# Row vectors of two chunked scans: replicated to 128 partitions by DMA instead of by one-row matrix products

**Profiler page.** How to read it: one execution, slowest core, us unless ns; L and a number is a source line. 1 busy time by engine, 2 the same in 40 slices (tenths; PEclk the granted TensorE clock), 3 DMA queues, 4 the chain that set the end, 5 groups by cost and what they waited for, 6 DMA issues and landing times.

```text
span 1444.4 us, 15359 instructions
## 1 busy us (share of the span) xinstructions
PE 1323.1 (92%) x6320; PEld 984.7 (68%) x6320; DVE 537.3 (37%) x1018; ACT 236.5 (16%) x332; POOL 154.9 (11%) x201
## 2 busy tenths in 40 slices
PE   5999899999999999999999999999999959999920
PEld 2788688877877888888888867777668734444410
DVE  0627414563535020003554543341245363111138
ACT  1122111121111010002322222220000111111110
POOL 1000004880000000000000011101000011000042
PEclk9999999999999999999999999999999959999965
DMA  9612211110433221211101165538471535999741
GB/s 389 240 59 88 65 59 35 58 60 30 162 115 146 74 101 59 88 59 59 59 29 59 50 214 176 175 116 286 173 301 76 207 136 176 348 359 346 292 147 68
DMA packets 31556, 207.24 MB, mean 143 GB/s; under 512 B 3737, under 2 KB 4089, under 8 KB 17273
## 3 DMA queue, kind: packets, MB, share of 16 engines
q1 hardware_dynamic: 17616, 148.98, 28.1%
q0 software_dynamic: 13872, 57.30, 11.4%
HBM read 174.63 MB, written 32.00 MB: 143 GB/s over the span
## 4 chain that ended last, share of the span: by engine, by line
PE 85%; DMA 6%; DVE 6%; ACT 1%; issue 1%; POOL 0%; SPq 0%; DVEq 0%; ACTq 0%; POOLq 0%
PE PS L600 55%; PE PS L1123 6%; PE PS L1035 4%; PE PS L1141 3%; DMA proj<-in_wexp 3%; PE PS L629 2%; PE PS L716 1%; PE PS L982 1%; DMA proj<-in_wstream 1%; PE PS L920 1%; PE PS L726 1%; DMA ring<-in_wexp 1%; PE PS L755 1%; PE PS L910 1%; PE PS L1114 1%
## 5 line engine op out<-in xcount | busy, mean ns | idle before, releaser
L600 PE MATMUL PS<-uT,ring 128*128 128x272 f32 x2688 | 635.9, 395 | 6.9 <-ACT proj L1242 6.6
L600 PEld LDWEIGHTS PS<-uT,ring 128*128 128x128 f32 x2688 | 507.1, 190 | 123.5 <-issue 14.4
L600 PE MATMUL PS<-proj,ring 128*128 128x272 f32 x768 | 181.6, 394 | 0.0
L600 PEld LDWEIGHTS PS<-proj,ring 128*128 128x128 f32 x768 | 144.6, 190 | 32.4 <-issue 2.8
L1123 PE MATMUL PS<-proj,work 128*128 128x512 f32 x160 | 70.8, 595 | 2.9 <-DMA proj<-in_wexp 2.9
L1035 PE MATMUL PS<-ring,merged 128*128 128x256 f32 x256 | 59.4, 391 | 0.0
L1035 PEld LDWEIGHTS PS<-ring,merged 128*128 128x128 f32 x256 | 49.5, 196 | 8.5 <-issue 1.6
L1123 PEld LDWEIGHTS PS<-proj,work 128*128 128x128 f32 x160 | 29.6, 190 | 37.4 <-issue 36.7
L1753 DVE TENSOR_TENSOR work<-PS,tg 128x512 f32<-128x512 f32 x8 | 5.5, 692 | 121.2 <-PE PS L878 121.0
L2054 DVE TENSOR_TENSOR work<-work,PS 128x256 f32<-128x256 f32 x16 | 6.7, 421 | 110.7 <-ACT work L1445 110.7
L1123 PE MATMUL PS<-ring,work 128*128 128x512 f32 x96 | 44.2, 615 | 2.0 <-DMA ring<-in_wexp 2.0
(11 more groups left out here) (431 smaller groups left out, 1384.2 us busy)
## 6 DMA issues: line engine op xcount, KB each, us to landing
ring<-in_wstream SPq DMA_DIRECT2D x79, 1024.0 KB, 5.1
proj<-in_wexp SPq DMA_DIRECT2D x10, 3072.0 KB, 13.4
ring<-in_wexp SPq DMA_DIRECT2D x6, 3072.0 KB, 11.9
expert_rows<-proj SPq DMA_DIRECT2D x16, 512.0 KB, 12.7
proj<-in_caug POOLq DMA_DIRECT2D x10, 514.0 KB, 6.0
out_cm_s<-proj POOLq DMA_DIRECT2D x10, 514.0 KB, 4.5
proj<-in_wstream SPq DMA_DIRECT2D x4, 1024.0 KB, 16.0
expert_rows<-proj POOLq DMA_DIRECT2D x1, 4096.0 KB, 14.1
```

The costliest lines, as they stand in the source:

```text
L600: last = mm(acc(mi)[:, h, :], wblk(b % RING, kt, mi), rhs[:, kt, h * HALF:(h + 1) * HALF], start=kt == 0, stop=kt == KT - 1)
```

**Old kernel.**

- median of 3 runs: 1447.35 us (1445.74 to 1449.72)
- the profiled execution: its time: 1446.17 us
- its span (first to last instruction): 1444.4 us
- mean granted TensorE clock: 0.961 of full speed
- PE busy: 1323.1 us, 92%
- DVE, ACT, POOL busy: 537.3, 236.5, 154.9 us
- mean DMA rate: 143 GB/s

**Reference program.**

```python
# SSD (16 heads of 64, 2 groups of 8 heads, state 128)
cum = cumsum(dt * A)                                # one row per head
w   = (C_l . B_s) * exp(cum[l] - cum[s]) * dt[s]    # masked to s <= l
y   = w @ x + (C @ state) * exp(cum)
# mLSTM (4 heads of 256)
m    = max(m_state, running max of dmat)            # one row per head
wts  = exp(dmat - m) * (q . k)                      # masked
num  = wts @ v + exp(m_state - m) * (state @ q)     # "weight" row times q
```

**Modification.** The rows are copied once to a DRAM tensor `row_copies` of 24 rows (three small DMAs by POOL behind `rows_ready`). For each step SP then issues DMAs whose source repeats the DRAM rows for all 128 partitions, and whose target is the tile of the exponents itself: `cum_rows` writes 8 rows of 128 elements per partition into `Es` (512 KB in runs of 512 B), `max_rows` writes 2 rows into `Em` (128 KB), and from the second chunk on the 2 weight rows twice into `qs` (2 times 128 KB). DVE subtracts and multiplies in place, SBUF with SBUF, where it read PSUM. The one-hot products of the prompt scans are gone from PE; the samples keep theirs. The wait for `ssd_out`, which stood before `ssd_rows`, moves to `ssd_back`. Three semaphores between DVE and ACT are merged into `row_dve`; their order stays.

```diff
+            def cum_rows(s):
+                c, g = STEPS[s]
+                if s >= 2:
+                    sp.wait_ge(ssd_yp, s - 1)
+                src = rowcopy[8 * g:8 * g + 8, c * P:(c + 1) * P].unsqueeze(0).to_broadcast([P, 8, P])
+                sp.dma_start(Es[:, g * 1024:(g + 1) * 1024].rearrange("p (h l) -> p h l", h=8), src).then_inc(row_block[g], 16)
+
+            def max_rows(s):
+                c, g = STEPS[s]
+                if s >= 2:
+                    sp.wait_ge(ml_num, s - 1)
+                else:
+                    sp.wait_ge(ssd_yp, NS + 1)
+                at = lambda r: rowcopy[r + 2 * g:r + 2 * g + 2, c * P:(c + 1) * P].unsqueeze(0).to_broadcast([P, 2, P])
+                sp.dma_start(Em[:, g * 256:(g + 1) * 256].rearrange("p (h l) -> p h l", h=2), at(16)).then_inc(row_block[g], 16)
+                if c:
+                    q4 = qs[:, g * 512:(g + 1) * 512].rearrange("p (h k l) -> p h k l", h=2, k=2)
+                    for k in range(2):
+                        sp.dma_start(q4[:, :, k, :], at(20)).then_inc(row_block[g], 16)
+
+            scan_fill = [("up", 0), ("up", 1), ("up", 2), ("up", 3), ("gate2", 0), ("poolw", 0), ("br2", 0), ("gate2", 1)]
             for b in range(RING, AT["ada", N_ADA_LAST]):
                 weight_block(b)
+                if b == AT["xbc", 3] + RING:
+                    sp.wait_ge(rows_copied, 48)
+                    cum_rows(0)
+                    cum_rows(1)
+                if b == AT["gate0", 0]:
+                    max_rows(0)
+                    max_rows(1)
+                for s in range(NS - 2):
+                    if b == AT[scan_fill[s]] + RING:
+                        cum_rows(s + 2)
+                    if b == AT[FILL[s]] + RING:
+                        max_rows(s + 2)
...
+            pool.wait_ge(rows_ready, 1)
+            pool.dma_start(rowcopy[0:16, :], G[0:16, 2, :]).then_inc(rows_copied, 16)
+            pool.dma_start(rowcopy[16:20, :], G[64:68, 3, :]).then_inc(rows_copied, 16)
+            pool.dma_start(rowcopy[20:24, :], G[64:68, 5, :]).then_inc(rows_copied, 16)
...
-            def ssd_rows(s):
-                c, g = STEPS[s]
-                cols = slice(c * P, c * P + P)
-                if s:
-                    pe.wait_ge(ssd_out, s)
-                for h in range(8):
-                    last = mm(banks(6, 2)[:, h * P:(h + 1) * P], row16(8 * g + h), G[0:16, 2, cols],
-                              start=True, stop=True)
-                last.then_inc(ssd_bc, 1)
...
             def ssd_back(s):
                 _, g = STEPS[s]
                 pe.wait_ge(ssd_ytok, s + 1)
+                if s:
+                    pe.wait_ge(ssd_out, s)
...
-                for r in range(2):
-                    for j in range(2):
-                        last = mm(PS[:, 7, (2 * r + j) * P:(2 * r + j + 1) * P], row4(2 * g + j),
-                                  G[64:68, 3 + 2 * r, cols], start=True, stop=True)
-                last.then_inc(ml_rows, 1)
...
-                dve.wait_ge(ssd_bc, s + 1)
+                dve.wait_ge(row_block[g], 16 * (c + 1))
                 e = Es[:, g * 1024:(g + 1) * 1024]
-                do(v.tensor_tensor(x8(e), x8(banks(6, 2)), bc(tg[:, c, 16 + 8 * g:24 + 8 * g].unsqueeze(2), [P, 8, P]), ALU.subtract))
+                do(v.tensor_tensor(x8(e), x8(e), bc(tg[:, c, 16 + 8 * g:24 + 8 * g].unsqueeze(2), [P, 8, P]), ALU.subtract))
```

More of the change, by code:

```diff
@@ L125, in program @@
             y_out_rows, ssd_p, conv_p, cm_p, mm_p, pool_p, ssd_s, conv_s, cm_s, mm_s, pool_s, pool_old,
-            u2rows, yrows):
+            u2rows, yrows, rowcopy):
     with ExitStack() as ctx:
@@ L283, in program @@
         ada_rows, ada_psum = sem("ada_rows"), sem("ada_psum")
[L284 to L288, removed]
+        ada_ready, u_ready, gates_psum, xrow_ready, row_dve = (
+            sem("ada_ready"), sem("u_ready"), sem("gates_psum"), sem("xrow_ready"), sem("row_dve"))
+        rexp_ready, rln_ready, rowexp_ready, rows_ready = (
+            sem("rexp_ready"), sem("rln_ready"), sem("rowexp_ready"), sem("rows_ready"))
+        rows_copied, row_block = sem("rows_copied"), [sem(f"row_block{g}") for g in range(2)]
         tok_psum, tok_ready, m_ready = sem("tok_psum"), sem("tok_ready"), sem("m_ready")
@@ L301, in program @@
                              "ml_sd", "ml_hn", "ml_hT", "ml_out"))
-        ml_st, ml_stdone, ml_upd, ml_updone, ml_rows, ml_rep, ml_inter, ml_nb = (
-            sem(n) for n in ("ml_st", "ml_stdone", "ml_upd", "ml_updone", "ml_rows", "ml_rep", "ml_inter", "ml_nb"))
+        ml_st, ml_stdone, ml_upd, ml_updone, ml_rep, ml_inter, ml_nb = (
+            sem(n) for n in ("ml_st", "ml_stdone", "ml_upd", "ml_updone", "ml_rep", "ml_inter", "ml_nb"))
         caug_moved = [sem(f"caug_moved{i}") for i in range(NCB)]
@@ L773, in _ @@
             ssd_in(0)
-            ssd_rows(0)
             for s in range(NS):
@@ L782, in _ @@
                 fill(s, 2)
-                if s + 1 < NS:
-                    ssd_rows(s + 1)
             L, cols = NT - TP, slice(TP, NT)
@@ L1211, in _ @@
             do(nc.scalar.activation(exl[0:16, 0, 0:1], vv("a_log", 0)[0:16], ACT.Exp))
-            act.wait_ge(rabs_ready, 1)
+            act.wait_ge(row_dve, 1)
             do(nc.scalar.activation(G[0:68, 1, :], G[0:68, 1, :], ACT.Exp, scale=-1.0), rexp_ready)
-            act.wait_ge(rw_ready, 1)
+            act.wait_ge(row_dve, 2)
             do(nc.scalar.activation(G[0:68, 5, :], G[0:68, 2, :], ACT.Ln), rln_ready)
@@ L1225, in row_exponentials @@
             def row_exponentials():
-                act.wait_ge(cumd_ready, 1)
+                act.wait_ge(row_dve, 3)
                 do(nc.scalar.activation(G[0:16, 3, :], G[0:16, 2, :], ACT.Exp))
@@ L1517, in _ @@
             dve.wait_ge(xrow_ready, 1)
-            do(v.scalar_tensor_tensor(G[0:68, 1, :], G[0:68, 0, :], -1.0, G[0:68, 0, :], ALU.mult, ALU.max), rabs_ready)
+            do(v.scalar_tensor_tensor(G[0:68, 1, :], G[0:68, 0, :], -1.0, G[0:68, 0, :], ALU.mult, ALU.max), row_dve)
             dve.wait_ge(rexp_ready, 1)
-            do(v.tensor_scalar(G[0:68, 2, :], G[0:68, 1, :], 1.0, None, ALU.add), rw_ready)
+            do(v.tensor_scalar(G[0:68, 2, :], G[0:68, 1, :], 1.0, None, ALU.add), row_dve)
             do(v.tensor_scalar(G[0:68, 3, :], G[0:68, 2, :], -1.0, None, ALU.add))
@@ L1556, in _ @@
                 do(v.tensor_tensor(segs(G[:, 4, :], r16)[k], bc(cum_[:, :, w - 1:w], [16, n, w]), cum_, ALU.subtract))
-            dve.sem_inc(cumd_ready, 1)
+            dve.sem_inc(row_dve, 1)
             dve.wait_ge(rowexp_ready, 1)
@@ L1692, in _ @@
                                bc(cc("smask")[0:L, :].unsqueeze(1), [L, 2, L]), ALU.mult))
-            dve.wait_ge(ssd_bc, NS + 1)
+            dve.wait_ge(ssd_bc, 1)
             e = Es[0:L, 0:512]
@@ L1760, in ml_exponents @@
                 e = Em[:, g * 256:(g + 1) * 256]
[L1761 to L1764, removed]
+                dve.wait_ge(row_block[g], 16 * (4 + 1 + 3 * c))
+                e2 = e.rearrange("p (h l) -> p h l", h=2)
+                do(v.tensor_tensor(e2, bc(tg[:, c, 64 + 2 * g:66 + 2 * g].unsqueeze(2), [P, 2, P]), e2, ALU.subtract))
                 do(v.tensor_scalar(e, e, 0.0, None, ALU.min), ml_d)
                 if c:
-                    do(v.tensor_tensor(qs[:, g * 512:(g + 1) * 512].rearrange("p (h k l) -> p h k l", h=2, k=2),
-                                       proj[:, 4 * g:4 * g + 4, cols].rearrange("p (h k) l -> p h k l", h=2),
-                                       bc(two(256).unsqueeze(2), [P, 2, 2, P]), ALU.mult), ml_qs)
+                    q4 = qs[:, g * 512:(g + 1) * 512].rearrange("p (i l) -> p i l", i=4)
+                    do(v.tensor_tensor(q4, proj[:, 4 * g:4 * g + 4, cols], q4, ALU.mult), ml_qs)
                 else:
@@ L2253 @@
     args.append(nc.dram_tensor("expert_rows", (P * NB, D), F32).ap())
+    args.append(nc.dram_tensor("row_copies", (24, NT), F32).ap())
     program(nc, *args)
```

**Predicted.** PE, busy 92% of the span, was taken as the bound. 24.5 us of removed products less 1.0 (steps 3, 4) and 1.0 (step 5) gave 22.5 us, so 1423.7 profiled and a median of 1425, range 1418 to 1432.

**After the run.** New time over old: 0.9825, so faster.

| | before | changed |
|---|---|---|
| median, us | 1446.55 (4 runs, 1445.48 to 1449.72) | 1421.55 (4 runs, 1419.3 to 1424.18) |
| ratio | | 0.9825 [0.9807, 0.9844] |
| profiled execution, us | 1446.2 | 1422.9 |
| its span, us | 1444.4 | 1421.0 |

The change makes the kernel 1.75% faster, 25 us by the medians and 23.3 us by the two profiled executions. The prediction was 1425 (1418 to 1432), made of 22.5 us between profiled executions. The median before is now that of four runs; the prediction had three of them and 1447.35 us.

A forecast was written before the change was run, and what follows sets the result against it.

The forecast's parts named there:

- stalls, steps 3 and 4: SSD scan: POOL's windows delay DVE's chain, so PE waits for weights; 1.0 us for both steps together (0 to 2.5).
- step 5: SSD scan, hole in `pool_linear` where PE waits for ACT: between +3.5 and -2.8 us, taken as -1.0.
- What leaves PE: One-hot products of both scans, start to start: 1.97 us a step in SSD, 1.09 in mLSTM, together 24.5 us.
- The copies and the loads: Three copies to DRAM on POOL and row loads on SP, both scans: land before they are needed, cost nothing.
- I take about 11: SSD row load from issue to landing: about 11 us, within 10 to 17.6, hidden against the 19.3 us available.
- the rival: Row loads land late and set PE's and DVE's pace; 1465 us at 28 us to landing; chance 0.05.
- held: SSD step 5: L1632 waits for POOL's long instruction, exponential moves up 9 us, hole grows to 4.8 us, -2.8.
- part (b): DVE's subtraction, now with both inputs in SBUF: 1.23 us without POOL, up to 1.23 + 2.35 us beside L474.
- mLSTM and what follows: mLSTM scan: subtraction still fits by 1.1 us, cost nothing; samples' stage, projection and experts move up as a whole.
- The forecast case: Whole kernel: DVE's waiting for POOL takes 0.5 to 4 us of 24.5, 1421.5 to 1427; chance 0.50.
- Clean: DVE meets no POOL instruction at the wrong time, SSD step 5's hole goes: 28.0 us saved, 1419; chance 0.18.
- a sign that there is no lock: SSD scan: DVE's subtraction at 1.23 us in all eight steps would show the forecast wrong about DVE waiting for POOL.

The follow-up runs named there:

- the experiment: The changed kernel with the SSD row loads of steps 2 to 7 issued one weight block later: 1469.07 us, one run.
- the split: Changed kernel with ACT emptying pooled tiles ahead of the exponential, plus step 6's first dense group started with six of eight tiles: 1416.97 us, ratio 0.9783.

**Why the prediction was right, point by point.**

| term, us | predicted | in the profiles |
|---|---|---|
| SSD products | 8 x 1.97 = 15.8 | 8 x 2.17 = 17.4 |
| mLSTM products | 8 x 1.09 = 8.7 | 8 x 1.28 = 10.2 |
| stalls, steps 3 and 4 | -1.0 | 0 |
| step 5 | -1.0 | -2.3 |
| step 6 | 0 | -1.9 |
| step 0 and the distance 0-1 | 0 | -0.6 |
| ahead of the scan | 0 | -0.9 |
| output and experts' stages | 0 | +1.4 |
| sum | 22.5 | 23.3 |

The mechanism was right: the products removed from PE came off the path. That the sum came within 0.8 us is in part luck. The products gave 3.1 us more than predicted, the stall of 1.0 us in steps 3 and 4 didn't come and the last stages gave 1.4 us; against that stand 1.3 us more in step 5 and 3.4 us in three places to which the prediction gave nothing. A second execution of the same kernel has +0.5 us where the table has -2.3 (step 5).

- **What leaves PE.** Right in mechanism, shown by the products put back, and too small by 0.2 us a step in either scan. The prediction took the products from start to start and left the seam out. 3.1 us in all.
- **The copies and the loads.** Right that they cost nothing: DVE never waited for a row in the changed kernel. The step "I take about 11", for issue to landing with the weight load ahead of it in the queue, was mis-sized: 6.8 us measured (6.2 to 8.0), nearer to its bound of 5.1. The argument that nothing of this size lands later than 12.5 us was misread: in the kernel before, 512 KB of `expert_rows` took 12.7 us and 512 KB of `out_ssd_p` 15.5 us. The conclusion held all the same. The price of a late row, worked out for the rival, was of the right kind: 1469 us measured in the experiment, 1465 worked out for another lateness.
- **Steps 3 and 4.** The stall that was forecast didn't come. In step 4 the prediction had two cases, DVE held by POOL's window (-0.8) or getting past it (+0.9). It got past: L1646 started at 285.51, 7.0 us earlier than before, the subtraction at 286.56, and POOL's L514 only at 288.03. The subtraction was done when POOL's long read began. L1662 did meet L514 and took 2.11 us, and the weights were still ready at 291.82, 2.05 us before PE wanted them.
- **Step 5.** Right in its place and its mechanism. The case "held", with L1632 as the instruction that is held, was the true one: L1656, the same instruction in the changed kernel, lost 2.04 us, as L1632 had lost 1.8 in the kernel before. The exponential moved up by 10.5 us, not 9, PE's wish by 11.5 us, so the hole is 3.08 us and not 4.8. In the first profile the step is mis-sized by 1.3 us: of its -2.3 us 1.1 are the hole and 1.2 the pair behind it (6.80 against 5.59 us before). In the second, with no slow pair, it gained 0.5 us. What was wrong is part (b), which priced the subtraction at 2 us or more beside POOL: it lost 0.15 us, since POOL's instruction started behind it.
- **Step 6.** The step that failed is the first one, "what leaves PE": it counted all eight instances as pure gain and didn't ask what they covered. L716 of step 6 ran while ACT emptied `pool_linear`'s last tiles (before: 342.32; in the changed kernel the empty place is the hole of 1.64 us at 333.1). PE's own removed work had hidden another engine's. With the products back the hole is gone, and the split took 0.7 us of it back (1.70 to 1.01), which shows what it waits for.
- **Step 0.** A wait of 0.35 us for L1662, which waited for an exponential with an ACT_TABLE_LOAD of 1.28 us ahead of it; not foreseen.
- **mLSTM and what follows.** No hole, as predicted. The tail moved up as a whole, and 1.4 us more: PE's waits for the experts' `proj` weights fell from 2.9 to 1.5 us. In the second profile of the same kernel these waits were 4.6 us. So this term changes between executions of one kernel, and nothing here shows it to be a property of the change.
- **The rivals.** The forecast case, 1421.5 to 1427, holds the time only by 0.05 us, and its lower bound doesn't follow from its own words: 0.5 us lost of 24.5 gives 1423.4. "Clean", at 1419, is nearer to the time (1421.55) than the forecast's 1425, but what it says didn't happen: DVE met POOL and the hole of step 5 stayed. The terms that brought it below 1425 are the products, the stall that didn't come and the last stages. The late rows were made by one weight block, and gave the loss that was foreseen.
- **The signs.** Of the signs of being right, the steps came closer by 2.2 us and not 2.0, and step 6 by 0.27 only; the slow stretch behind the hole stood in one profile of two. The subtraction took 1.22 to 1.38 us in all eight steps, which the prediction had as a sign that there is no lock. That sign sat on the wrong instruction: the lock is in L1646, L1656 and L1662.

The Trainium skill (SBUF — State Buffer, Who interferes with whom) has it that a DVE instruction in a 2-port mode (one that uses the pair of ports shared with GpSimd besides its own) contends with GpSimd, and that whoever issues first gets the shared pair for the whole instruction while the other fully blocks. It counts `tensor_scalar` among the instructions that can enter such a mode, and has two SBUF inputs contend with GpSimd's reads. Step 5 agrees from both sides: POOL's L500 began at 307.03, 1.0 us before the running subtraction ended, and took 3.21 us, where a slightly larger one of the same line at 300.35 took 1.94; L1656, a TENSOR_SCALAR behind the subtraction, took 2.73 instead of 0.69 us and ended 0.56 us after L500. The trace doesn't show the mode of L1656.

**What to carry to other kernels.**

When work is removed from the engine that bounds, look at every instance of it for what another engine did meanwhile: of the eight in the SSD scan most were pure time, and one was cover for ACT. Measure the removed work from the end of what precedes it to the start of what follows, in one piece and in two, since the seam between two forms counts too. And when a wait is left behind another engine's, ask first whether that engine could have done the work before its own wait: a few lines of order, with one group of products split, gave back some 5 us here, though DVE was still held by POOL.

**What the runs showed of the hardware.**

- A load of 512 KB from a DRAM copy to all partitions, in 1024 runs of 512 B, landed in 6.8 us, 1.7 us later than twice the bytes of weights in long runs (1024 KB, 5.1 us).
- The lock between DVE and POOL hit an instruction with a single operand in SBUF (L1656, 2.73 us) harder than the one with two that the change introduced (1.38 us); which one meets POOL is a matter of starts, not of operands alone.
- The same hole had half clock behind it in one execution of the changed kernel (3.08 us, granted clock 0.50, pair 6.80 us) and not in another (3.22 us, clock 1.00, pair 3.91 us). With the SSD rows alone it was there again (3.23 us, pair 6.75 us), and the kernel before had a slow pair behind 2.01 us (5.59 us). With holes of about 1 us, in five kernels, the pair took 3.90 us each time. What decides between the executions stays open; no run here tells it.
